# A transformer layer on eight cores: staging rooms with lifetimes of their own, and own-query chunks in two split slots

## What was changed

- **Buffers.** The fixed groups of staging buffers become a list of `rooms`, each with an address, a first and a last entry of the stream, a semaphore, and what must be over before its first use. There are 6 throughout; others open and close as tiles die. Those in the normed input's tiles open from the second chunk of FV1 on, two by two, instead of all at WO; more open through WO and FF.
- **Split slots.** Own-query chunks alternate between slots 1 and "q" where three were used in the first seven rounds. Slot "s" moves, and its memory is two rooms from FV0+1 to FV0+14.
- **Modulation.** For the blocks from the third on, half of the first-stage modulation (`near_ada`) moves from TensorE to VectorE. The first four later blocks come turned and are reduced over a row with the broadcast silu(c) (`tensor_tensor_reduce`), with no matmul behind them. The order of the first stage's entries and matmuls is rewritten.
- **Relative bias.** Its table loads half its columns, at the start of FK0; ScalarE writes the far half from a constant per head.
- **Second norm.** The scaling by the row factor is folded into a diagonal matrix in the turning matmul; ScalarE and VectorE share what follows.
- **Small ones.** Matmuls on constants keep TensorE at work at the start, and the compression's matmuls lie between the own-query ones.

```diff
-    return {FK0 + 14: range(4), FK0 + 19: range(4, 8)}.get(c, range(0))
+    i = c - FK0 - 12
+    return range(i - i // 5, i - i // 5 + 1) if i in (0, 1, 2, 3, 5, 6, 7, 8) else range(0)
 
 
...
-            out += [("ada", n) for n in (a, a + 1) if n < NFIRST_ADA] + [("split", 4 * b + i)]
+    out += [("ada", a) for a in range(BCH + 4, 2 * BCH)] + [("split", 6), ("split", 4)]
+    out += [("ada", a) for a in range(2 * BCH, 2 * BCH + 2)] + [("split", 5)]
+    out += [("ada", a) for a in range(2 * BCH + 2, 2 * BCH + 4)] + [("split", 7)]
+    for b in range(2, PAIRS):
+        near, far = BCH * b + 4, BCH * (b + 1)
+        for i, turn in enumerate(((near, near + 1), (near + 2, near + 3), (far, far + 1), (far + 2, far + 3))):
...
 
 
-NSTAGE = 5
-NMORE = 10
-NEARLY = 5
...
-            if n < ROUNDS_MORE:
-                s = (0, "s")[n % 2] if i == 0 else (1, "q", "r")[own % 3]
-            else:
-                s = 0 if i == 0 else (1, "q")[own % 2]
+            s = (0, "s")[n % 2] if i == 0 else (1, "q")[own % 2]
         elif c < WO:
...
-REL_AT = FK0 + 38
+REL_AT = FK0
+FAR = 2 * P
 
...
+
+        rooms = [(RS + 4096 * i, 0, end, i, None) for i in range(NSTAGE)]
+        rooms += [(RACC + 4096, 0, e(SMALL - 4), more, None), (G + 12288, 0, e(SMALL - 4), more + 1, None),
+                  (RNK, 0, e(SMALL), more + 2, None), (RNK + 4096, 0, e(SMALL), more + 3, None)]
+        rooms += [(HQ + 4096 * i, 0, e(FV0 if i < 2 else SMALL - 4), more + 4 + i, "squares") for i in range(4)]
+        rooms += [(HQ + 8192 + 4096 * i, e(FV0 + 1), e(FV0 + 14), more + i, "split s") for i in range(2)]
+        rooms += [(RNV + 4096 * i, e(FV0 + 23), e(WO + 12), more + 4 + i, "nv") for i in range(2)]
+        rooms += [(F + 4096 * i, e(WO + 6), end, more + i, "fk0") for i in range(2)]
+        rooms += [(H + 32768 * half + 4096 * i, e(FV1 + i + 2), end, late + 2 * i + half, f"h{i}") for i in range(5) for half in range(2)]
+        rooms += [(RQ + 4096, e(WO + 14), end, more + 6, "nq")]
+        rooms += [(F + 8192 + 4096 * i, e(WO + 18), end, more + 2 + i, "fv0") for i in range(2)]
+        rooms += [(RACC, e(WO + 30), end, more + 7, "acc"), (RACC + 4096, e(WO + 30), end, more + 8, "acc")]
+        rooms += [(HQ + 4096, e(WO + 32), end, more + 5, "turned"), (RQ, e(FF + 6), end, more + 4, "fq")]
+        rooms += [(RNK + 8192, e(FF + 8), end, more + 9, "ny")]
+        rooms += [(HQ + 8192 + 4096 * i, e(FF + 24), end, more + 10 + i, "g1") for i in range(2)]
+        rooms += [(RNK, e(FF + 30), end, more + 12, "second norm")]
...
         def oldest(i):
...
-                open_ += LATE
-            age = {n: (last_in[n], n) if last_in[n] is not None else (first_later - 1 if n in LATE else -1, n) for n in open_}
-            return min(open_, key=lambda n: age[n])
...
+                    sp.wait_ge(v_pe, NU + NH)
+                    sp.wait_ge(w_used, WO + 12)
...
+                    sp.wait_ge(line_out, 2 * 16)
+                    sp.wait_ge(first_sb, PAIRS + 1)
+                    sp.wait_ge(ada_used, ada_count(NFIRST_ADA - 1))
+                    sp.wait_ge(w_lo, SMALL - 4)
+                    sp.dma_start(silu_row[:, :], bass.AP(tensor=silu_d.tensor, offset=0, ap=[[0, P], [1, D]])
+                                 ).then_inc(line_in, 16)
...
-                    sp.wait_ge(w_used, finished(FK0 + 5 * ROUNDS_MORE - 1))
+                    sp.wait_ge(w_used, SMALL - 4)
                     for h in range(NH):
-                        sp.dma_start(rel[:, h, :], bass.AP(tensor=line_d.tensor, offset=h * NLINE,
-                                                           ap=[[1, P], [1, S]])).then_inc(rel_in, 16)
-                if kind == "split" and n == FK1 - 1:
...
                     for r in range(2):
                         g = 2 * j + r
                         last = mm(PS[32 * g:32 * g + 32, use[f"first{b + 1}"][0], :], cz[:, 4 * i + g, :],
...
+            mm(PS[:, 2, 0:NH], onehot[:, 0:P], relb[:, :], start=True, stop=True).then_inc(line_pe, 1)
+            def warm(n):
+
+                for i in range(n):
+                    mm(bank_of("nk0")[:, 0:P], ones[:, :], ones[:, :], start=True, stop=True)
+
+            warm(8)
             for n in range(4):
...
                 columns("fk0", c, (0,))
                 own(names[0], 2 * (i % 4), c + 1, ohi, olo)
+                if i in (2, 3):
+                    hidden(4 * (i - 2))
                 columns("fk0", c, (1,))
...
+                if b == 0:
+                    pe.wait_ge(diag_done, 1)
+                for half in range(2):
+                    o = begin(f"h2{'AD'[half]}{b}")
+                    for i in range(2):
+                        k = 4 * b + 2 * half + i
+                        last = mm(o[:, P * i:P * (i + 1)], x1[:, P * k:P * (k + 1)], diag[:, :], start=True, stop=True)
+                    last.then_inc(h2_pe, 1)
...
-            act.wait_ge(rh_done, 1)
-            for i in range(4):
-                cols = slice(CW * i, CW * (i + 1))
-                f(xr[:, cols], x1[:, cols], ACT.Copy, scale=r2[:, :]).then_inc(xr_done, 1)
...
+                    last = f(h2f[:, k, :], bank_of(f"h2A{b}")[:, P * i:P * (i + 1)], ACT.Identity, bias=mod[:, 2, k:k + 1],
+                             scale=mod[:, 3, k:k + 1])
...
                 part, w = acc[:, k % 2, :], src[:, :]
+                if b < 4:
+                    if op == 0:
+                        dve.wait_ge(line_in, 3 * 16)
+                    v.tensor_tensor_reduce(out=w, in0=w, in1=silu_row[:, CHUNK * (k % 2):CHUNK * (k % 2 + 1)], scale=1.0,
+                                           scalar=0.0, op0=ALU.mult, op1=ALU.add,
+                                           accum_out=halves[:, k // 2, k % 2:k % 2 + 1]).then_inc(ada_acc, 1)
+                    return
...
+            def near_ada(b, i):
+
+                if b < 3 or b >= PAIRS:
+                    return
+                a = BCH * b + i
+                w = staged(dve, "ada", a)
+                for r in range(2):
+                    k, part = 4 * (i // 2) + 2 * (i % 2) + r, w[:, CW * r:CW * (r + 1)]
+                    if k == 0:
+                        dve.wait_ge(first_sb, b)
+                        v.tensor_scalar(facc[:, :], part, silu_c[:, k:k + 1], None, ALU.mult).then_inc(facc_done, 1)
+                    else:
+                        dve.wait_ge(facc_done, acc_no[0])
+                        v.scalar_tensor_tensor(out=facc[:, :], in0=part, scalar=silu_c[:, k:k + 1], in1=facc[:, :],
+                                               op0=ALU.mult, op1=ALU.add).then_inc(facc_done, 1)
+                    acc_no[0] += 1
...
+                    return
+                dve.wait_ge(facc_done, 8 * (b - 2))
+                dve.wait_ge(ada_used, ada_count(BCH * (b + 1) - 1))
+                dve.wait_ge(mod_pe, b + 1)
+                v.tensor_tensor(asum[:, :], bank_of(f"first{b + 1}"), facc[:, :], ALU.add).then_inc(first_sb, 1)
...
+                    then(v.tensor_tensor(mod[:, comp, ks], halves[:, :, 0], halves[:, :, 1], ALU.add))
+                    then(v.tensor_tensor(mod[:, comp, ks], mod[:, comp, ks], par[:, r:r + KT][:, ks], ALU.add))
...
-            v.tensor_reduce(r2[:, :], ss4[:, :], AX.X, ALU.add).then_inc(rh_ln, 1)
+            dve.wait_ge(rh_done, 1)
+            v.tensor_scalar(diag[:, :], ident[:, :], r2[:, :], None, ALU.mult).then_inc(diag_done, 1)
```

More of the change, by code:

```diff
@@ L167, in turn_of, with on_dve, ada_count @@
 def turn_of(c):
-    return (c + 2) % 4 if c < 4 else c
+    return (c + 2) % 4 if c < 4 else {6: 4, 4: 5, 5: 6}.get(c, c)
+def on_dve(a):
+    return 3 * BCH <= a < NFIRST_ADA and a % BCH < 4
+def ada_count(a):
+    return sum(on_dve(n) == on_dve(a) for n in range(a + 1))
 def finished(c):
     if c < SMALL:
-        return c - c % 4 + (3, 4, 1, 2)[c % 4]
+        return c - c % 4 + (2, 3, 1, 4)[c % 4]
     if FK0 <= c < FV0:
@@ L395, in hybrid_layer, with e @@
         where = {entry: i for i, entry in enumerate(plan)}
[L396 to L400, removed]
+        def e(c):
+            return where["split", c]
+        end, late, more = len(plan), NSTAGE, NSTAGE + 10
+        rooms = [(RS + 4096 * i, 0, end, i, None) for i in range(NSTAGE)]
@@ L401, in hybrid_layer @@
+        rooms += [(RNK + 8192, e(FF + 8), end, more + 9, "ny")]
+        rooms += [(HQ + 8192 + 4096 * i, e(FF + 24), end, more + 10 + i, "g1") for i in range(2)]
+        rooms += [(RNK, e(FF + 30), end, more + 12, "second norm")]
+        stage = [at(f"stage{i}", [P, CHUNK], F32, room[0]) for i, room in enumerate(rooms)]
         landed, before, slot_no = [], [], []
-        in_slot, last_in = [0] * (HQS[-1] + 1), [None] * (HQS[-1] + 1)
+        in_signal, last_in = [0] * (NSIGNAL - 4) + [16] * 4, [None] * len(rooms)
@@ L499, in free_slot @@
             def free_slot(i):
-                if slot_of(i) in LATE and before[i] is None:
-                    sp.wait_ge(w_used, WO)
-                if slot_of(i) in HQS and before[i] is None:
```

(82 more changed lines are left out.)

326 lines of the change are left out of this document (180 added, 146 removed).

## The program it belongs to

```
mod = silu(c) @ ada_w + ada_b                       # 6 vectors of 2048
sh1, sc1, g1, sh2, sc2, g2 = split(mod, 6)
h = rms_norm(x, norm1_gain) * (1 + sc1) + sh1
fq, fk, fv, ff, nq, nk, nv, ng = split(h @ w_in)    # 8 + 8 heads of 128
o_fox = forgetting_attention(rms(fq), rms(fk), fv, ff)
o_nsa = native_sparse_attention(rms(nq), nk, nv, sigmoid(ng), ...)   # compressed, selected, window
y = concat(rms_norm(o_fox), rms_norm(o_nsa))
x = x + g1 * (y @ w_out)
h2 = rms_norm(x, norm2_gain) * (1 + sc2) + sh2
x = x + g2 * ((silu(h2 @ w_gate) * (h2 @ w_up)) @ w_down)            # d_ff 5632
```

## Where the time went without the edit

| what | value |
|---|---|
| time, median of 3 | 1007.64 us (1005.01 to 1008.29) |
| the profiled execution's own time / span of its slowest core | 1013.0 us / 1011.3 us |
| TensorE busy | 928.8 us, 92% |
| VectorE / ScalarE busy | 725.1 us, 72% / 482.7 us, 48% |
| moved by DMA | 284.30 MB, mean 281 GB/s |
| chain that ended last | PE 45%, DMA 31%, DVE 11%, issue 6%, ACT 5% |

### Its profile

One profiled execution on the slowest core, in us unless ns is written; L12 is line 12 of the kernel. 1 busy time (PEld: TensorE's weight loads), 2 busy tenths in 40 slices (PEclk: granted clock), 3 DMA queues, 4 the chain that ended last, 5 costly groups with the idle time before them and its releaser, 6 DMA issues.

```text
span 1011.3 us, 11887 instructions; the slowest of 8 cores (992.4 to 1011.3 us)
## 1 busy us (share of the span) xinstructions
PE 928.8 (92%) x4209; PEld 685.0 (68%) x4209; DVE 725.1 (72%) x798; ACT 482.7 (48%) x646; POOL 36.9 (4%) x49
## 2 busy tenths in 40 slices
PE   4899999999999598999999979879999999999998
PEld 0456666766788486778666657668887676666665
DVE  2354544539677578888889757979997887877777
ACT  2322222225443311343343357678776676666665
POOL 1000000002000310000000001000000000000000
PEclk9899999999999887989999999979999999999999
DMA  9999998436889979998988999959999999999995
GB/s 265 323 320 325 316 280 238 132 104 188 262 261 309 218 238 287 290 285 264 289 271 256 272 309 301 324 184 330 319 335 326 336 324 326 324 331 327 328 328 199
DMA packets 79675, 284.30 MB, mean 281 GB/s; under 512 B 9045, under 2 KB 9301, under 8 KB 78975
## 3 DMA queue, kind: packets, MB, share of 16 engines
q1 hardware_dynamic: 79616, 283.54, 89.0%
HBM read 282.95 MB, written 0.54 MB: 280 GB/s over the span
## 4 chain that ended last, share of the span: by engine, by line
PE 45%; DMA 31%; DVE 11%; issue 6%; ACT 5%; SPq 1%; DVEq 0%; ACTq 0%
DMA stage<-in_weights 27%; PE PS L571 12%; PE PS L573 11%; PE PS L572 11%; DMA stage<-in_ada 3%; PE PS L631 3%; DVE wlo L1342 3%; DVE acc L1355 2%; DMA xk<-in_x_keys 2%; PE PS L805 1%; PE PS L683 1%; ACT whi L1038 1%; PE PS L891 1%; DVE wlo_x L1342 1%; PE PS L860 1%
## 5 line engine op out<-in xcount | busy, mean ns | idle before, releaser
L1038 ACT ACTIVATE whi<-stage 128x1024 fp32r<-128x1024 f32 (+1 forms) x183 | 189.8, 1040 | 271.4 <-DMA stage<-in_weights 177.6
L1342 DVE TENSOR_TENSOR wlo<-stage,whi 128x1024 fp32r<-128x1024 f32 (+1 forms) x183 | 219.4, 1205 | 53.2 <-ACT whi L1038 43.5
L1355 DVE SCALAR_TENSOR_TENSOR acc<-stage,silu_c,acc 128x1024 f32<-128x1024 f32 x98 | 122.5, 1284 | 20.3 <-DMA stage<-in_ada 19.3
L571 PE MATMUL PS<-hhi,whi 128*128 128x512 f32 x200 | 87.1, 436 | 3.1 <-DVE hlo L1397 3.1
L1342 DVE TENSOR_TENSOR wlo_y<-stage,whi_y 128x1024 fp32r<-128x1024 f32 x63 | 77.1, 1224 | 16.4 <-ACT whi_y L1038 13.7
L1342 DVE TENSOR_TENSOR wlo_x<-stage,whi_x 128x1024 fp32r<-128x1024 f32 x63 | 77.1, 1224 | 14.5 <-ACT whi_x L1038 10.4
L573 PE MATMUL PS<-hhi,wlo 128*128 128x512 f32 x200 | 79.3, 397 | 0.0
L572 PE MATMUL PS<-hlo,whi 128*128 128x512 f32 x200 | 79.3, 396 | 0.0
L571 PE MATMUL PS<-whi,h2hi 128*128 128x512 f32 x176 | 72.9, 414 | 6.8 <-DVE wlo L1342 5.0
L1038 ACT ACTIVATE whi_x<-stage 128x1024 fp32r<-128x1024 f32 x63 | 66.7, 1059 | 17.5 <-DMA stage<-in_weights 13.5
L1038 ACT ACTIVATE whi_y<-stage 128x1024 fp32r<-128x1024 f32 x63 | 66.7, 1059 | 17.1 <-DMA stage<-in_weights 13.2
(11 more groups left out here) (372 smaller groups left out, 1772.6 us busy)
## 6 DMA issues: line engine op xcount, KB each, us to landing
stage<-in_weights SPq DMA_DIRECT2D x316, 512.0 KB, 17.4
stage<-in_ada SPq DMA_DIRECT2D x176, 512.0 KB, 7.2
stage<-in_w_first SPq DMA_DIRECT2D x32, 384.0 KB, 13.7
xk<-in_x_keys SPq DMA_DIRECT2D x4, 1024.0 KB, 11.6
stage<-in_w_cmp SPq DMA_DIRECT2D x8, 512.0 KB, 6.3
rel<-line_d SPq DMA_DIRECT2D x8, 256.0 KB, 7.8
x<-in_x_own SPq DMA_DIRECT2D x1, 1024.0 KB, 8.6
out<-x SPq DMA_DIRECT2D x2, 256.0 KB, 2.0
```

Source lines behind the costliest of these rows:

```text
L571: mm(o, s_hi, m_hi, start=start, stop=False)
L1038: f(whi[c][:, 0:width(c)], src[:, 0:width(c)], ACT.Copy).then_inc(w_hi, 1)
L1342: v.tensor_tensor(wlo[c][:, 0:n], src[:, 0:n], whi[c][:, 0:n].bitcast(F32), ALU.subtract).then_inc(w_lo, 1)
L1355: v.scalar_tensor_tensor(out=part, in0=w, scalar=silu_c[:, k:k + 1], in1=part, op0=ALU.mult, op1=ALU.add).then_inc(ada_acc, 1)
```

## On the chip

Faster: a run takes 5.4% less time than it did.

The kernel after takes 952.5 us (median of 5, 951.43 to 968.82) against 1007.64 us (also the median of 5, 1005.01 to 1008.29); the ratio is 0.9457 [0.9439, 0.9474].

A forecast was written before the change was run, and what follows sets the result against it. The prediction took the 284.30 MB of loads as the floor, 867 us at 328 GB/s. Gains of 14, 14, 11 plus a little, and 5 us made 44 us: 1008 - 44 = 964 us, range 938 to 985 us.

The forecast's parts named there:

- The floor: Over the whole run, 284.30 MB of loads at 328 GB/s take 867 us, about 140 us below the time.
- The first stage: Modulation chunks moved from TensorE to VectorE free about 11 us; with smoother order and earlier start, 14 us gained.
- The middle: From 250 to 600 us, fewer small matmuls, a sixth buffer, rooms and earlier relative bias recover 14 of 38 idle us.
- Around the output projection and the second norm: Rooms opening from FV1 on carry loads over the gap: 11 us of 11.5 us, plus a little before it.
- 5 us at the end of the feed-forward: Already paced by loads, the feed-forward keeps its rate and gains perhaps 5 us from a shorter end.
- The way to a slower kernel: Two own-query slots, 26 us more VectorE work put TensorE behind splitting at low clock: 1015 us; slower by over 0.3%: 0.04.

## Review

### Why the prediction was right, and which term was too small

The forecast was 964 us (938 to 985) and the kernel took 952.5 us, ratio 0.9457 [0.9439, 0.9474]. Of the 11.5 us between the two nearly all lies in one term, the middle of the run. Gains of stages below are differences between the medians over the eight cores of each profile, which add up to 56.0 us for 55.1 us between the times.

**Main cause.** Both kernels load 284.30 MB. The kernel after holds its loads up less, as it has more free memory for them and the table no longer holds up their queue, and its TensorE has less to do in the first stage: by 700 us it had loaded 204.6 MB instead of 185.6 MB, and 19.0 MB at 328 GB/s are 58 of the 60.7 us by which the spans of the two slowest profiled cores differ. Four parts carry it. Putting one back alone in the kernel after cost, by the median span of the cores at a granted clock of 0.98 or more (948.4 us for the kernel after): the relative-bias table late and whole, 1 MB more to load, 7.3 us; the rooms in the normed input's tiles opened at the output projection and none added behind them 7.6 us; the 20 modulation chunks on TensorE 8.4 us; five staging buffers instead of six, without the two rooms in the fourth split slot's memory, 7.0 us. The first three were measured on another chip than the 948.4 us, and the kernel before took 2.5 us less there, so their costs may be up to 2.5 us larger. With all four back the cores took 997.0 us, near the 1000.4 us of the kernel before (both by the cores at a clock of 0.97 or more): 48.6 us instead of the sum of 30.3 to 37.8 us. By the slowest core, and so with the cores whose clock was lower, it took 1026.54 us against 1006.97 us for the kernel before.

**The floor was the loads.** The forecast took the loads as the floor and the rest as idle or slow loading. This fits: the lead in bytes accounts for 58 of 60.7 us, as said. In the kernel after the windows from 550 us on move 330 to 332 GB/s until the last.

**The first stage, 14 us expected.** Right: the gain was 14.4 us. The forecast said that each of the 20 chunks moved to VectorE frees 0.55 us of TensorE, 11 us in all; from 60 to 280 us TensorE's matmuls on modulation chunks fell from 26.4 to 14.7 us. With the chunks back on TensorE the stage ended 11.9 us later.

**The middle, 14 us expected.** Too small. From the start of the forget keys with the own queries to the end of the value groups the gain was 9.0 + 12.8 + 3.7 = 25.5 us, though two split slots instead of three took 5 to 7.6 us away there, for which the forecast's sum had no term. What was mis-sized is what the table and the buffers give. The forecast counted the table's late arrival as one item in a list without a size, while the trace of the kernel before had it whole: SyncE held its queue for 8.6 us, the table's 2 MB went ahead of the weights, TensorE stood idle for 11.0 us, and its granted clock was then 0.50. With the table late again in the kernel after, TensorE stood idle for 13.8 us and the stage of the forget keys took 124.4 us instead of 114.2 us on the core compared. The buffers were a second item of that size: with five instead of six, and without the two rooms in the slot's memory, the first value group took 70 to 75 us instead of 64 to 68 us. The small matmuls behind the first four later modulation blocks, which are gone, were 9.6 us of busy TensorE over the whole run, and not only the 5.9 us of the stretch from 300 to 420 us that the forecast named; what they gave back in time was not measured.

**Around the output projection and the second norm somewhat over 11 us, and 5 us at the end of the feed-forward.** Right together, wrong in place, and in part by luck. The projection and the norm gained 2.0 us and the feed-forward 14.1 us, 16.1 us for some 16 us. The idle loading that the forecast put around the norm lies for the most part behind it: on the slowest core of the kernel before, the first 34.8 us of the feed-forward load at 241 GB/s, which loses 9.2 us against 328 GB/s, and in the kernel after its first 29 us load at 333 GB/s. That stage also began with some 178.2 MB loaded instead of 176.9 MB, 4 us at 328 GB/s, and the 106 MB left at 331 instead of 328 GB/s give 3 us more, an estimate; together these make some 16 of the 16.5 us by which it is shorter on the two slowest cores. The end, for which 5 us were forecast, is not shorter by more than 1 us: the loads of weights stop about 12 us before the end of the span in both kernels (at 999 of 1011.3 us and at 939 of 950.6 us). So the 5 us were right as a sum and wrong as a cause. The shorter chain of the norm, from the row factor to the first feed-forward matmul, 658.9 to 665.2 us before and 615.1 to 621.0 us after, is only 0.4 us. ScalarE's waits for weights in the feed-forward fell from 44.7 + 13.5 + 13.2 = 71.4 us to 19.1 + 12.6 + 7.5 = 39.2 us. With the rooms opened at the projection alone and none behind, the stage began earlier (615.6 us instead of 619.2 us) and took 339 us instead of 331 us.

TensorE's busy time says little about its pace here. In the feed-forward of the kernel after it is busy for 50.00 of the 50 us from 700 to 750 us with 224 matmuls, and for 47.21 us from 850 to 900 us with 194: 6% less busy for 13% fewer matmuls. The Trainium skill, "Trainium Kernel Development and Optimization", "Best Practices", says to judge the distance to the roofline by MFU (the share of peak arithmetic that is reached) and the busy share of weight loads rather than by that of the matmuls. The trace agrees: weight loads are busy for 41.04 and 34.37 us in these windows, 16% less.

**The way to a slower kernel, 1015 us.** It did not come, though half of it was there. Two split slots instead of three do put TensorE behind the splitting: with a third slot in the memory of two rooms the cores took 940.8 us, 7.6 us less than the kernel after, or 5.1 us if the 2.5 us between the chips are taken off, as this too was measured on the other one; and the stage of the own queries took 106 to 109 us instead of 114 to 115 us. VectorE, busy for 44.45 us of the 50 us from 100 to 150 us now, kept up: moving the chunks to it gained 8.4 us all told. The loss of 5 to 7.6 us is small beside the rest, and the low clock did not come either: TensorE's granted clock was 0.97 to 1.00 in the windows from 200 to 350 us.

**Left open.** How much the four parts together cost beyond the sum of their single costs: 4 us, if three spans at a clock of 0.98 (median 990.4 us) are set against the sum with the chips' 2.5 us on three parts, or 18 us without either; and which pairs bring it. What of the table's cost is its hold-up and what the 1 MB more to load, 3 us at 328 GB/s. The rooms opened earlier and those added behind them were only put back together, and so were the sixth buffer and the two rooms in the slot's memory. The small matmuls behind the later modulation, the turned chunks, the new chain of the norm and the matmuls that keep TensorE at work at the start were not tried alone. With four parts back the cores stood 3.4 us from the kernel before, but that kernel had three split slots in most of the own-query stage, worth 5 to 7.6 us in the kernel after. By these numbers the untried parts may hold some 10 us, an estimate.

### What to carry to other kernels

Where loads set the pace, count the bytes that have arrived by given times, for both kernels: it shows in which stretch a gain or a loss arises. Compare stages over all cores and not by the slowest core alone: here that moved the gain of one stage from 6.4 to 3.7 us. A load that must wait for its place belongs where the place is free early: here a wait of 8.6 us in the queue and the 2 MB behind it left TensorE idle for 11.0 us, and its granted clock was 0.50 in the window behind. Before a split slot is given up for a load buffer, look at what the splitting engine waits for: here it was free slots, and the slot was worth 5 to 7.6 us more than two buffers.

### What the runs showed of the hardware

- The same share of busy DMA engines moved different amounts: 186 GB/s at 0.65 in the kernel before and 224 GB/s at 0.64 in the one after; 328 GB/s at 1.00, but 153 GB/s at 0.88 while the bias table went through. So idle shares alone, 109 us before and 78 us after by 50 us windows, explain only 31 of the 60.7 us; bytes explain 58.
- After an idle stretch of TensorE its granted clock fell to the lower level: 1.93 us busy in the 10 us from 340 to 350 us in the kernel before, then 0.50 in the next 10 us.
- One kernel, unchanged, took 952.5 us in one measurement and 967.24 us in another, while the cores at a clock of 0.98 or more agreed within 1.3 us (947.2 and 948.4 us).
